# Both low parts of a folded pair on VectorE, and modulation products placed sooner, in the norm and DFT stage of an eight-core Fourier and recurrence block

## The chip, the cores and the metric

The kernel runs on all 8 cores of one Trainium2 chip, as one program in one launch, with no exchange between the cores. Each core owns 256 of the 2048 tokens, and works through all 2048 where the mathematics asks for it. The metric is the device time in microseconds of the slowest core. Weights and activations are float32; a product with float32 accuracy is made of three passes over a high and a low part of each operand.

## The reference, cut to what matters

One layer: a norm of the token rows with a position embedding added, a token mixer with a Fourier branch and a gated recurrence, an output projection, and a squared-ReLU channel mixer. The stage of this document is the first: the norm of all 2048 rows, the modulation vectors, and the real 2-D DFT.

```python
pos = _sincos_2d(rows, GRID_W, D).astype(x.dtype)
xl = _layernorm(x + pos[None], ln_in_g, ln_in_b)
xc = _layernorm(ctx, ln_in_g, ln_in_b)
...
    mod_l = jnp.split((jax.nn.silu(c) @ w_ada[l] + b_ada[l])[:, None, :], N_MOD, axis=-1)
    mod_c = jnp.split(jax.nn.silu(c_ctx) @ w_ada[l] + b_ada[l], N_MOD, axis=-1)
...
    hl = _modulate(xl, mod_l[0], mod_l[1])
    pl = jnp.split(hl @ w_in[l] + b_in[l], PROJ_SPLITS, axis=-1)
...
def _fourier_mix(u):
    B, T, _ = u.shape
    ug = u.astype(jnp.float32).reshape(B, T, FOURIER_GROUPS, FOURIER_GROUP_DIM)
    y = jnp.fft.fft2(ug, axes=(1, 3), norm='ortho').real
    return y.reshape(B, T, FOURIER_WIDTH).astype(u.dtype)
```

## The kernel before, in words

**Tiling.** The 2048 rows are 16 tiles `xt` of 128 rows by 1024 columns. The DFT over positions is taken before the input projection, on the normed rows. Tile k and tile k + 8 make a pair (k = 0 to 7): their sum is the even fold, their difference the odd fold, each of 768 columns (the other 256 columns come later, in four "dft" units). The order of work is the tiles 0, 8, 1, 9, ... so that a pair is complete every second step.

**The joined loop.** Every engine runs its own list of steps i, joined by semaphores. On VectorE (lines 1530 on) a step i adds the row part of the position embedding from a PSUM bank (`add_rows`, L1185), takes the statistics of the tile before (L1194, L1197), and forms a reciprocal (L1201). In odd steps from 5 on it folds a pair (`fold`, L1208, two instructions of 128x768, the odd fold first); in even steps from 6 on it subtracts the high part of the even fold (`fold_low`, L1214). After the last steps it builds the raw halves of the dft units (L1162) and their low parts (L1178). ScalarE normalises the tiles (L903) and makes the high parts (`fold_high`, L912). GpSimd adds the column part of the position embedding (`add_columns`, L1674), takes the low parts of the DFT tables (`dfl`, L1660) and, in the kernel before, the low part of the odd fold in two halves of 384 columns (`fold_low_odd`, L1660 by its helper), and it issues the stores of normed tiles to scratch memory (L1664). Its steps wait for VectorE: an even step for the folds of a pair (`folded`), an odd step for the low part of the even fold (`fold_lo`).

**TensorE.** For each pair and each of its two halves (`par` 0 even, 1 odd) there is one `first_dft`, 12 matmuls (L463 to L465): 16 halves, numbered 2k + par, 0 to 15. The odd half waits for `fold_lo_odd`. Behind a half may stand a `modulation(g)`, and behind the first eight the `position` product of a later tile (L502, L503), for which `add_rows` waits. A modulation product g (0 to 7, L485, 8 matmuls by the trace) takes 128 rows of the modulation weights, two blocks of 512 KB. Two sets of buffers `adar` hold them: SyncE loads those of 0 and 1 among the rows of x, and those of g from 2 on only when product g - 2 is done (L437, `load_modulation`). Product 0 also waits until bank 1 has been read for the seventh tile (`pos_ev` 7).

**What follows.** When half 15 is done, ScalarE and VectorE copy the spectrum from its banks (`first_spectrum`, L916 to L918, L1247 to L1249), TensorE goes on with `last_dft` of unit 0, `mod_columns` (L493), `last_dft` of unit 1 and the transposes (L545); VectorE forms the modulation columns (`first_mods`) when `mod_columns` is done, then the raw half of unit 3 and the low part of unit 2, for which the third `last_dft` waits. The order behind it is a written plan whose steps name the units that they take.

Of the kernel before, what the change touches and what calls it, by code (L numbers as in the profile page):

```python
# [34 lines left out]
KD = D // P  # L35
# [11 lines left out]
FIRST = 768  # L47
NDFT = 2 * (D - FIRST) // P
ADA_UP_TO = 7
ADA_AT = (1, 3, 5, 7, 9, 11, 12, 13)  # L50
STORES = dict(zip(range(12, 26), (8, 9, 2, 3, 10, 4, 11, 5, 12, 6, 13, 7, 14, 15)))
POS_BANKS = (4, 5, 6, 7, 2, 3, 1, 0)
SPECTRUM = (4, 5, 0, 1, 2, 3, 6, 7)
ODD_LOW = "gpsimd"
ACC_LATE = 2
C_U, C_Q, C_V, C_FF, C_FB, C_OG, C_G = 0, BR, 2 * BR, 3 * BR, 4 * BR, 5 * BR, 6 * BR
EARLY, LATER = 0, 1
# [190 lines left out]
def build_program(nc, d):  # L248
# [134 lines left out]
    def fold_buffer(k, par):  # L383
        return 2 * (k % 2) + par
# [36 lines left out]
    with ctx, nc.Block() as block:  # L421
# [38 lines left out]
        def _(pe):  # L460
# [14 lines left out]
            def modulation(g):  # L475

                if g == 0:
                    pe.wait_ge(s["silu_s"], 1)
                    pe.wait_ge(s["pos_ev"], 7)
                for m in range(2):  # L480
                    pe.wait_ge(s["ld_ada"][2 * (g % 2) + m], 16 * (g // 2 + 1))
                for m in range(2):
                    for j in range(2):
                        c = 32 * (2 * m + j)
                        last = nc.tensor.matmul(bank[1][c:c + 32, :], sil[:, g, :], adar[2 * (g % 2) + m][:, j * 512:(j + 1) * 512],  # L485
                                                start=(g == 0), stop=(g == KD - 1))
                    last.then_inc(s["ada_mm"], 1)
# [8 lines left out]
            def position(i):  # L496

                t = ORDER[i]
                if i >= KD:
                    pe.wait_ge(s["pos_ev"], i)  # L500
                out = bank[POS_BANKS[min(i, KD - 1)]]
                nc.tensor.matmul(out[:], pselr[:, t, :], prowh[:], start=True, stop=False)  # L502
                nc.tensor.matmul(out[:], pselr[:, t, :], prowl[:], start=False, stop=True).then_inc(s["pos_mm"], 1)  # L503

            def first_dft(k, par):

                b = fold_buffer(k, par)
                if par == 0:
                    pe.wait_ge(s["dft_lo"], k + 1)
                    pe.wait_ge(s["fold_lo"], k + 1)  # L510
                elif ODD_LOW == "gpsimd":
                    pe.wait_ge(s["fold_lo_odd"], 2 * k + 2)
                else:
                    pe.wait_ge(s["fold_lo_odd"], k + 1)
                for i in (2 * par, 2 * par + 1):
                    tab = (dfh[:, k, i * P:(i + 1) * P], dfl[k][:, i * P:(i + 1) * P])
                    mm3(bank[4 + i][:], tab, (frh[b][:, 0:512], frl[b][:, 0:512]), k == 0, k == KD - 1)
                    last = mm3(bank[2 + par][:, i % 2 * 256:i % 2 * 256 + 256], tab, (frh[b][:, 512:FIRST], frl[b][:, 512:FIRST]),
                               False, k == KD - 1 and i % 2 == 1)
                last.then_inc(s["fold_mm"], 1)  # L520
# [256 lines left out]
            pe.wait_ge(s["pos_ev"], 6)  # L777
            for par in range(2):
                nc.tensor.matmul(bank[2 + par][:], none[:], psel[:, 0:4, :], start=True, stop=False)
            for k in range(KD):  # L780
                for par in range(2):
                    first_dft(k, par)
                    if 2 * k + par in ADA_AT:
                        modulation(ADA_AT.index(2 * k + par))
                    if 2 * k + par + KD < NTT:
                        position(2 * k + par + KD)
            for kind, a, take in plan:
# [49 lines left out]
                elif kind == "out":  # L837
                    k = a[0]
# [303 lines left out]
        def _(dve):  # L1142
# [68 lines left out]
            def fold_low(k):  # L1211
                dve.wait_ge(s["fold_hi"], 2 * k + 2)
                b = fold_buffer(k, 0)
                nc.vector.tensor_tensor(frl[b][:], fr[b][:], frh[b][:].bitcast(F32), ALU.subtract).then_inc(s["fold_lo"], 1)  # L1214
                if ODD_LOW == "vector":
                    b = fold_buffer(k, 1)
# [430 lines left out]
        def _(pool):  # L1647
# [11 lines left out]
            def minus(out, full, hi, sem_):  # L1659
                nc.gpsimd.tensor_tensor(out, full, hi.bitcast(F32), ALU.subtract).then_inc(sem_, 1)  # L1660
# [15 lines left out]
            def fold_low_odd(k, half):  # L1676
                b, c = fold_buffer(k, 1), slice(half * FIRST // 2, (half + 1) * FIRST // 2)
                pool.wait_ge(s["fold_hi"], 2 * k + 1)
                minus(frl[b][:, c], fr[b][:, c], frh[b][:, c], s["fold_lo_odd"])

            add_columns(0)
            for i in range(max(STORES) + 1):
# [6 lines left out]
                if 1 <= i <= KD:  # L1689
                    pool.wait_ge(s["dft_hi"], i)  # L1690
                    minus(dfl[i - 1][:], dfr[i - 1][:], dfh[:, i - 1, :], s["dft_lo"])
                if ODD_LOW == "gpsimd" and 6 <= i < NTT + 6:
                    fold_low_odd((i - 6) // 2, i % 2)
# [149 lines left out]
```

## Time and profile before

| | us |
|---|---|
| median of 3 runs | 801.52 |
| lowest of them | 801.4 |
| the profiled execution, its own time | 800.32 |
| its span on the slowest core (core 3) | 798.5 |
| spans of the other cores | 787.4 to 797.8 |
| start of half 0 / end of half 15 on core 3 | 37.54 / 102.85 |

The span runs from the first to the last instruction; the 1.8 us between it and the execution's time lie around it. All times below are of core 3, from the span's start. In a timeline a row gives start, duration, engine, line and operation; what stands in brackets is idle time of that engine ahead of it and what ended it. A row's end may lie some 0.08 us behind the next row's start, since instructions of one engine overlap at their ends.

### The profile page before, as it was taken

How to read it: one execution, taken by the hardware profiler on the slowest of the kernel's cores; microseconds unless marked ns; L12 is line 12 of the kernel's file. 1: busy time of each engine (PE TensorE's matmuls, PEld its weight loads, DVE VectorE, ACT ScalarE, POOL GpSimd, SP SyncE). 2: the span in 40 equal slices, each digit the busy share in tenths (PEclk: the TensorE clock that was granted, in tenths of full speed). 3: DMA queues.
4: the chain of work that ended last, by engine and by line, in shares of the span. 5: the costliest groups of instructions: out<-in, count | busy, mean ns of one | idle time of the engine just before them, and what ended most of it. 6: DMA issues, size and time to landing. Idle time of an engine off the chain costs nothing. (4 is left out here: it accounts for less than half of the span.)

```text
span 798.5 us, 11195 instructions; the slowest of 8 cores (787.4 to 798.5 us)
## 1 busy us (share of the span) xinstructions
PE 715.5 (90%) x4452; PEld 630.4 (79%) x4452; DVE 504.7 (63%) x644; ACT 383.1 (48%) x599; POOL 278.7 (35%) x176
## 2 busy tenths in 40 slices
PE   3389789999999999999899989998869999999992
PEld 2156587778888989898799989897649899999982
DVE  3989666246356757669957798734694843443437
ACT  4657447563235434543334345442417556555560
POOL 3776522350202202202212535523623433233322
PEclk9999899999999999999999999999988999999997
DMA  8977942476316566564331435428846666666641
GB/s 255 324 224 253 325 152 80 144 244 221 130 56 210 180 186 198 179 208 152 112 106 53 160 106 155 130 85 208 260 139 212 184 185 187 188 186 191 190 143 53
DMA packets 38548, 138.77 MB, mean 174 GB/s; under 512 B 4256, under 2 KB 4256, under 8 KB 38464
## 3 DMA queue, kind: packets, MB, share of 16 engines
q1 hardware_dynamic: 31968, 114.31, 46.0%
q0 software_dynamic: 4560, 16.79, 6.3%
q10 hardware_dynamic: 1968, 6.96, 3.1%
q8 instruction: 35, 0.57, 0.3%
q14 instruction: 17, 0.14, 0.1%
HBM read 129.65 MB, written 8.40 MB: 173 GB/s over the span
## 5 line engine op out<-in xcount | busy, mean ns | idle before, releaser
L1178 DVE TENSOR_TENSOR low<-raw,high 128x1024 fp32r<-128x1024 f32 x104 | 153.0, 1473 | 168.0 <-ACT high L886 166.3
L463 PE MATMUL bank<-xs,high 128*128 128x256 f32 (+1 forms) x736 | 220.3, 299 | 5.6 <-DVE low L1178 3.5
L464 PE MATMUL bank<-xs,high 128*128 128x256 f32 (+1 forms) x736 | 216.8, 295 | 0.0
L465 PE MATMUL bank<-xs,low 128*128 128x256 f32 (+1 forms) x736 | 216.7, 294 | 0.0
L886 ACT CAST high<-raw 128x1024 fp32r<-128x1024 f32 x148 | 155.0, 1048 | 88.0 <-PE bank L465 42.2
L1656 POOL TENSOR_TENSOR low<-raw,high 128x1024 fp32r<-128x1024 f32 x44 | 115.2, 2624 | 137.0 <-ACT high L886 137.0
L463 PEld LDWEIGHTS bank<-xs,high 128*128 128x128 f32 x736 | 142.8, 194 | 11.7 <-DVE low L1178 4.7
L464 PEld LDWEIGHTS bank<-xs,high 128*128 128x128 f32 x736 | 142.7, 194 | 3.8 <-issue 0.2
L465 PEld LDWEIGHTS bank<-xs,low 128*128 128x128 f32 x736 | 142.6, 194 | 2.6
L1660 POOL TENSOR_TENSOR xs<-xf,xs 128x1024 fp32r<-128x1024 f32 x18 | 46.9, 2607 | 175.3 <-ACT xs L947 175.3
L1660 POOL TENSOR_TENSOR gl<-mr,gh 128x256 fp32r<-128x256 f32 x32 | 25.3, 792 | 104.5 <-ACT gh L990 104.4
L463 PE MATMUL bank<-wvh,xs 128*128 128x512 f32 x144 | 57.3, 398 | 0.0
L465 PE MATMUL bank<-wvh,xs 128*128 128x512 f32 x144 | 56.2, 390 | 0.0
L464 PE MATMUL bank<-wvl,xs 128*128 128x512 f32 x144 | 56.1, 389 | 0.0
L463 PE MATMUL bank<-high,gh 128*128 128x512 f32 x128 | 50.4, 394 | 1.5 <-DVE low L1178 0.9
L464 PE MATMUL bank<-low,gh 128*128 128x512 f32 x128 | 50.2, 392 | 0.0
L465 PE MATMUL bank<-high,gl 128*128 128x512 f32 x128 | 49.8, 389 | 0.0
L943 ACT ACTIVATE xf<-bank,shift,scale 128x256 f32<-128x256 f32 x72 | 34.7, 568 | 30.3 <-PE bank L584 30.3
L986 ACT ACTIVATE mr<-bank,small 128x256 f32<-128x256 f32 x32 | 15.2, 474 | 50.7 <-PE bank L465 50.7
L1352 DVE SCALAR_TENSOR_TENSOR acc<-raw,sil,acc 128x1024 f32<-128x1024 f32 x28 | 35.8, 1278 | 3.5 <-DMA raw<-in_w_ada 3.3
L1076 ACT COPY kT<-bank 128x512 f32<-128x512 f32 x18 | 9.8, 589 | 49.6 <-PE bank L634 49.6
L1067 ACT ACTIVATE sneg<-bank,small 128x256 f32<-128x256 f32 x28 | 11.7, 470 | 44.6 <-PE bank L465 44.6
(259 smaller groups left out, 1344.9 us busy)
## 6 DMA issues: line engine op xcount, KB each, us to landing
raw<-in_w SPq DMA_DIRECT2D x64, 512.0 KB, 3.5
raw<-in_w_ada SPq DMA_DIRECT2D x32, 512.0 KB, 5.5
raw<-in_w_later SPq DMA_DIRECT2D x20, 512.0 KB, 6.4
xt<-in_x SPq DMA_DIRECT2D x16, 512.0 KB, 16.9
adar<-in_w_ada SPq DMA_DIRECT2D x16, 512.0 KB, 8.5
raw<-in_wg SPq DMA_DIRECT2D x16, 512.0 KB, 3.5
scratch_xn<-xt POOLq DMA_DIRECT2D x14, 512.0 KB, 10.3
xin<-scratch_xn POOLq DMA_DIRECT2D x7, 1024.0 KB, 6.7
```

The lines of the kernel that those rows point to most:

```text
L463: nc.tensor.matmul(out, w[0], x[0], start=first, stop=False)
L464: nc.tensor.matmul(out, w[0], x[1], start=False, stop=False)
L465: return nc.tensor.matmul(out, w[1], x[0], start=False, stop=last)
L886: nc.scalar.copy(dst, raw[ring.slot[u]][:]).then_inc(s["high_s"], 1)
L943: last = nc.scalar.activation(xf[b][:, k, :], bank[f % 2][:, i * 256:i * 256 + 256], ACT.Identity, bias=shift[:, who, k:k + 1], scale=scal ...
L986: nc.scalar.activation(r[:], bank[n % 2][:, 0:OWN], ACT.Relu, bias=b1[:, n:n + 1]).then_inc(s["m1_ev"], 1)
L1067: last = nc.scalar.activation(sneg[job % 2][:, hh, :], bank[2 + f_fill(j, h) % 2][:, x * 256:x * 256 + 256], ACT.Sigmoid, bias=nfb[:, job, ...
L1076: nc.scalar.copy(kT[:, t, :], bank[6 + t][:]).then_inc(s["kt_ev"], 1)
L1178: nc.vector.tensor_tensor(lo, raw[ring.slot[u]][:], hi.bitcast(F32), ALU.subtract).then_inc(s["low_vector"], 1)
L1352: nc.vector.scalar_tensor_tensor(acc[:], r[:], sil[:, k, 0:1], acc[:], ALU.mult, ALU.add).then_inc(s["acc_done"], 1)
L1656: nc.gpsimd.tensor_tensor(lo, raw[ring.slot[u]][:], hi.bitcast(F32), ALU.subtract).then_inc(s["low_gpsimd"], 1)
L1660: nc.gpsimd.tensor_tensor(out, full, hi.bitcast(F32), ALU.subtract).then_inc(sem_, 1)
```

## The change

`ODD_LOW` is set to "vector": `fold_low` on VectorE then issues a second subtraction of 128x768 behind the first, for the odd fold, and GpSimd's two subtractions of 128x384 for each pair go. The waits of GpSimd's steps stay as they are. `ADA_AT` gives the half behind which each modulation product stands: before 1, 3, 5, 7, 9, 11, 12, 13; now two of them stand ahead of half 0 (written -1) and the others behind 3, 4, 6, 7, 9, 11.

```diff
-ADA_AT = (1, 3, 5, 7, 9, 11, 12, 13)
+ADA_AT = (-1, -1, 3, 4, 6, 7, 9, 11)
...
-ODD_LOW = "gpsimd"
+ODD_LOW = "vector"
...
             for par in range(2):
                 nc.tensor.matmul(bank[2 + par][:], none[:], psel[:, 0:4, :], start=True, stop=False)
+            for g in range(KD):
+                if ADA_AT[g] < 0:
+                    modulation(g)
             for k in range(KD):
                 for par in range(2):
                     first_dft(k, par)
-                    if 2 * k + par in ADA_AT:
-                        modulation(ADA_AT.index(2 * k + par))
+                    for g in range(KD):
+                        if ADA_AT[g] == 2 * k + par:
+                            modulation(g)
```

VectorE in pair 1, before: step 8 and step 9 (`frl_86` is the low part of the even fold of pair 1).

```order
L1185 TENSOR_TENSOR xt<-xt,bank 128x512
L1194 BN_STATS stats<-xt 128x6 x2
L1201 RECIPROCAL inv<-dev 128x2
L1197 BN_AGGR mv<-stats 128x2
L1214 TENSOR_TENSOR frl_86<-fr_82,frh_90 128x768
L1185 TENSOR_TENSOR xt<-xt,bank 128x512
```

The same place on VectorE now (its lines stand four further down in the changed file):

```order
L1189 TENSOR_TENSOR xt<-xt,bank 128x512
L1198 BN_STATS stats<-xt 128x6 x2
L1205 RECIPROCAL inv<-dev 128x2
L1201 BN_AGGR mv<-stats 128x2
L1218 TENSOR_TENSOR frl_86<-fr_82,frh_90 128x768
L1221 TENSOR_TENSOR frl_87<-fr_83,frh_91 128x768
L1189 TENSOR_TENSOR xt<-xt,bank 128x512
```

One instruction more, the low part of the odd fold, stands ahead of the next step's `add_rows`; so it is in all eight pairs. GpSimd at the same place, before (`frl_85` and `frl_87` are the odd folds' low parts of pairs 0 and 1):

```order
L1674 TENSOR_TENSOR xt<-xt,posc 128x512
L1660 TENSOR_TENSOR dfl_78<-dfr_70,dfh 128x512
L1660 TENSOR_TENSOR frl_85<-fr_81,frh_89 128x384
L1674 TENSOR_TENSOR xt<-xt,posc 128x512
L1660 TENSOR_TENSOR dfl_79<-dfr_71,dfh 128x512
L1660 TENSOR_TENSOR frl_87<-fr_83,frh_91 128x384
L1674 TENSOR_TENSOR xt<-xt,posc 128x512
```

And now:

```order
L1678 TENSOR_TENSOR xt<-xt,posc 128x512
L1664 TENSOR_TENSOR dfl_78<-dfr_70,dfh 128x512
L1678 TENSOR_TENSOR xt<-xt,posc 128x512
L1664 TENSOR_TENSOR dfl_79<-dfr_71,dfh 128x512
L1678 TENSOR_TENSOR xt<-xt,posc 128x512 x4
```

The additions `xt<-xt,posc` keep their order and stand closer behind each other; sixteen subtractions are gone from this queue. On TensorE, around halves 12 and 13 of pair 6, the difference (- before, + now; `adar` are the modulation weights):

```order
 L464 MATMUL bank<-frl_84,dfh 128x256
 L465 MATMUL bank<-frh_88,dfl_78 128x256
-L485 MATMUL bank<-adar_102,sil 32x512 x2
-L485 MATMUL bank<-adar_103,sil 32x512 x2
 L463 MATMUL bank<-frh_89,dfh 128x512
 L464 MATMUL bank<-frl_85,dfh 128x512
```

The modulation product that stood between the two halves is gone from there, and so is the one behind half 13; the last one now stands behind half 11.

## Rows read from the trace of the kernel before

**Rows 1.** Busy time in stretches (us, count), granted TensorE clock, DMA share, GB/s.
```profile
60.00:65.00 5.00, 5.00 (x28) 2.93 (x26) 5.00 (x9) 4.02 (x10) 3.14 (x4) 1.00 0.49 175
...
90.00:95.00 5.00, 3.32 (x12) 1.40 (x13) 5.00 (x4) 2.07 (x2) 4.29 (x6) 0.55 1.02 364
95.00:100.00 5.00, 5.00 (x26) 3.56 (x25) 0.08 (x1) 0.61 (x2) 0.00 (x0) 0.77 1.03 404
```
**Rows 2.** Timeline of TensorE, starts of halves 4, 6, 14, 15's end, modulation products.
```profile
58.18 0.47 PE L463 MATMUL bank<-frh,dfh 128*128 128x512 f32 x1 [0.47 <-DVE frl L1214]
...
65.43 0.47 PE L463 MATMUL bank<-frh,dfh 128*128 128x512 f32 x1 [0.30 <-DVE frl L1214]
...
91.68 1.94 PE L485 MATMUL bank<-adar,sil 128*32 128x512 f32 x8 [4.71 <-DMA adar<-in_w_ada]
...
97.55 1.06 PE L485 MATMUL bank<-adar,sil 128*32 128x512 f32 x8
98.54 0.50 PE L463 MATMUL bank<-frh,dfh 128*128 128x512 f32 x1
...
102.73 0.28 PE L465 MATMUL bank<-frh,dfl 128*128 128x256 f32 x1
...
110.72 0.35 PE L463 MATMUL bank<-dfh,high 128*128 128x256 f32 x1 [0.65 <-DVE low L1178]
```
**Rows 3.** Timeline of VectorE, one pair: steps 11 and 12.
```profile
57.96 0.67 DVE L1185 TENSOR_TENSOR xt<-xt,bank 128x512 f32<-128x512 f32 x1
...
59.99 2.13 DVE L1208 SCALAR_TENSOR_TENSOR fr<-xt,small 128x768 f32<-128x768 f32 x2
62.05 0.67 DVE L1185 TENSOR_TENSOR xt<-xt,bank 128x512 f32<-128x512 f32 x1
...
64.08 1.20 DVE L1214 TENSOR_TENSOR frl<-fr,frh 128x768 fp32r<-128x768 f32 x1
65.23 0.69 DVE L1185 TENSOR_TENSOR xt<-xt,bank 128x512 f32<-128x512 f32 x1
```
**Rows 4.** Timeline of VectorE, pair 1's low part and the step behind it.
```profile
45.64 3.15 DVE L1214 TENSOR_TENSOR frl<-fr,frh 128x768 fp32r<-128x768 f32 x1
50.94 0.69 DVE L1185 TENSOR_TENSOR xt<-xt,bank 128x512 f32<-128x512 f32 x1 [2.15 <-PE bank L503]
...
52.98 1.90 DVE L1208 SCALAR_TENSOR_TENSOR fr<-xt,small 128x768 f32<-128x768 f32 x2
```
**Rows 5.** Timeline of GpSimd beside them; the last row is the view of tile frl.
```profile
45.74 1.27 POOL L1660 TENSOR_TENSOR dfl<-dfr,dfh 128x512 fp32r<-128x512 f32 x1
46.98 0.99 POOL L1660 TENSOR_TENSOR frl<-fr,frh 128x384 fp32r<-128x384 f32 x1
48.87 1.27 POOL L1674 TENSOR_TENSOR xt<-xt,posc 128x512 f32<-128x512 f32 x1 [0.90 <-DVE frl L1214]
...
L1660 POOL TENSOR_TENSOR frl<-fr,frh x16: 991/1008/1965, 36.5 to 89.7; 128x384 fp32r<-128x384 f32 x16
```
**Rows 6.** Tile adar, issues from 66 to 74, then from 74 to 79 us.
```profile
DMA to landing us min/median/max: 5.7/7.3/8.9
...
L437 SPq DMA_DIRECT2D adar<-in_w_ada x2: 328/380/431, 78.2 to 78.6; - x2
...
DMA to landing us min/median/max: 8.0/10.5/13.0
```
**Rows 7.** Timeline of VectorE, end of the stage.
```profile
76.35 1.28 DVE L1194 BATCH_NORM_STATS2 stats<-xt 128x6 f32<-128x512 f32 x2
...
77.89 1.20 DVE L1214 TENSOR_TENSOR frl<-fr,frh 128x768 fp32r<-128x768 f32 x1
...
87.86 1.75 DVE L1214 TENSOR_TENSOR frl<-fr,frh 128x768 fp32r<-128x768 f32 x1
...
103.05 0.69 DVE L1247 COPY zf<-bank 128x512 f32<-128x512 f32 x1 [7.97 <-PE bank L465]
...
106.36 0.26 DVE L1231 TENSOR_TENSOR mc<-bank,small 128x16 f32<-128x16 f32 x2 [1.43 <-PE bank L493]
```

## The prediction

> **What bounds the kernel now.** I read the page with its slices first (the span stands in the table above), then the busy times in stretches of the first 110 us, then the timelines of TensorE, VectorE and GpSimd there, and last the issues of the modulation weights. Up to about 80 us VectorE sets the pace: it is busy 5.00 of 5 us at 60 to 65 [rows 1], and TensorE waits a little for its low part once a pair (0.47, 0.30) [rows 2]. Two neighbouring even halves start 7.25 us apart, so TensorE has 6.95 us of work in a pair and VectorE 7.27 (57.96 to 65.23) [rows 3]: nearly balanced. The end of the stage is bound otherwise. VectorE's last even low part starts at 87.86 [rows 7], but half 15 ends at 102.85, 0.12 behind the start of its last matmul (102.73) [rows 2]. Between them stands the modulation product behind half 12: it waited 4.71 us for a weight load issued at 78.2 and 78.6, which took up to 13.0 us [rows 2, 6]. At 90 to 95 and 95 to 100 the granted clock was 0.55 and 0.77 [rows 1], so part of the work behind that wait ran at 1.2 GHz and not at 2.4: that product took 1.94 us, the next one 1.06 [rows 2]. VectorE meanwhile waited 7.97 us for half 15 [rows 7]. So the place where the end is set is a transfer, and beside it VectorE has some 8 us to spare.
>
> **The modulation products.** Their number stays 8, so TensorE's work does not change. Products 0 and 1 move ahead of half 0. At half clock they cost 2 x 1.94 = 3.9 us [rows 2] from the moment when the seventh tile's rows are added, a step's statistics and a low part (together about 2.8 us) ahead of half 0's 37.54, so from 34.7 to 38.6: half 0 starts 1.1 us late. This is covered, as half 1 has then no GpSimd part to wait for. With it loads 2 and 3 are issued near 36.7 and 38.6, and every later load goes out behind a product that stands earlier. By the steps below half 6 can start near 65.1; with 2.3 for it and 1.0 for product 4, load 6 is issued near 68.5, where it was 78.2 before, and load 7 near 72.5. The nearest landings are 8.9 us (issued between 66 and 74) and 13.0 us (issued between 74 and 79) [rows 6]. I take 9 and keep 13: load 6 then lands at 77.5 (to 81.5), and product 6 stands behind half 9, which ends near 78.5. The 4.71 us wait is gone, or up to 3 us of it stays at another place. The SyncE queue keeps its order; its first projection weight stands behind load 7 and goes out sooner with it.
>
> **The odd low part on VectorE.** Eight instructions more. Alone one takes 3.15 - 1.27 - 0.99 = 0.89 us: the row of 3.15 had GpSimd's two subtractions of 1.27 and 0.99 beside it all the time [rows 4, 5], and lengthened by about their sum. With the overlap of neighbours I count 0.82 from start to start. What goes is GpSimd's share in VectorE's steady pair: the even low part took 1.15 from start to start (64.08 to 65.23) and comes to 0.82, the folds took 2.06 (59.99 to 62.05) [rows 3] and come to 1.82 (1.90 alone, less the overlap) [rows 4]. What comes is a new collision. GpSimd's odd step waits for the even low part and starts its `add_columns` 0.08 us behind its end (48.87) [rows 4, 5]. Before, VectorE then stood in `add_rows` and the statistics, which do not lengthen beside GpSimd (0.67 to 0.69 in every row) [rows 3, 4]. Now the odd low part runs there. By the row of 3.15 it lengthens by the whole 1.27, about 1.2 net. That price is bounded by 0 (GpSimd gives way) and 1.27. It holds for pairs 0 to 3, the last with tiles left to add.
>
> The Trainium skill (SBUF — State Buffer, Who interferes with whom) says that an instruction of VectorE with two SBUF inputs contends with a GpSimd instruction that reads SBUF, and that whoever issues first keeps the shared port while the other blocks. The first half agrees with the trace. The second would let the odd low part, which starts first, pass unhindered; but the row of 3.15 started at 45.64, 0.10 us ahead of GpSimd's 45.74, and was the one that lengthened. By the page the sum would be some 3.6 us lower.
>
> **The stage, step by step.** A step without folds takes 2.03 (57.96 to 59.99) [rows 3]. Pair 1 now: even low part from 45.64, 0.82, with `dfl` (1.27) still beside it, to 47.7; odd low part 0.82 + 1.2 to 49.7. `add_rows` of step 9 starts there instead of 50.94: its wait of 2.15 for a position product [rows 4] goes, because half 1 no longer waits for GpSimd. Then, with starts of steps: 9 at 49.7; 10 at 49.7 + 2.03 + 1.82 = 53.5; 11 at 53.5 + 2.03 + 0.82 + 2.0 = 58.4 (57.96 before); 13 at 58.4 + 8.7 = 67.1 (65.23 before); 15 at 67.1 + 7.5 = 74.6, as pair 4 has no collision. Folds of pair 5 end at 78.5, where they ended at 76.35; statistics take 1.54 (76.35 to 77.89) [rows 7], the even low part is ready at 80.9, the odd one at 81.7. The last folds keep their distances, with 0.8 more a pair and less idling between: the last even low part is ready at about 90.2, the odd one at 91.0.
>
> TensorE: two halves took 4.3 us (98.54 to 102.85) [rows 2]. Half 10 starts at 80.9. From there stand six halves and one product: 6 x 2.16 + 1.0 = 14.0, end at 94.9. From the other side, the last even low part at 90.2 + 4.3 = 94.5. The two agree; I take 94.9 for the end of half 15, against 102.85: 8.0 us sooner. Behind it VectorE must still do two raw halves and two low parts of 128x1024 (by 0.89 for 768 columns an estimate of 1.2 each, 4.7 in all) before the spectrum copies: it is free at 95.7, 0.7 us late. The next wait, 1.43 us for the modulation columns [rows 7], takes that up, and the 0.65 us wait of the third `last_dft` [rows 2] stays as it is. What follows is chained by semaphores and moves with it; nothing there has a time of its own, and the four projection weights are issued sooner.
>
> **Sum.** 800.32 - 8.0 = 792.3 for the profiled execution. All eight cores run the same program, so I take core 3's gain for the slowest one. The median of the runs stands 1.2 above the profiled execution, so 793.5.
>
> **The rivals.**
> - GpSimd gives way at the collision, 0 instead of 1.2 in three pairs. For it: one of its subtractions took 1.965 where the least took 0.991 [rows 5], so it can be the one that is held. Half 10 starts at 77.3, half 15 ends at 91.3: 11.6 us gained, 789.9. Against it: the row of 3.15. (The Trainium skill's SBUF page, cited above, speaks for this one.)
> - VectorE loses more: pair 0's odd low part also meets `add_columns` and `dfl` (2 x 1.27 = 2.5, not in my sum), and late loads or further collisions give 1.5 more. End at 98.9: 4 us gained, 797.5. For it: pair 1's row did lengthen by 2.3; against it: GpSimd issues two DMAs just then, and later has one addition a step.
> - The wait only goes elsewhere: load 6 late, TensorE's idle time grows in each pair, the chain behind the stage was covered by something I do not see. 801.5, no change.
> - Slower. Place: TensorE from half 8 on. A pair of VectorE is 8.7 us against 6.95 of TensorE's work, so TensorE idles 1.7 to 2.2 us a pair where it idled 0.4; if the granted clock falls for that, as it fell around the 4.71 us wait, halves take 4.0 (91.68 + 1.94 to 97.55) [rows 2]. From 73.9: 8 x 4.0 + 2 x 1.9 = 35.8, end at 109.7, 6.9 us lost: 808.4. It decides when the idling lowers the clock for four halves or more (1.9 us each). Against it: waits of 0.47 and 0.30 left the clock at 1.00, and none near 2 us is seen there, so it is open.
>
> **How the numbers follow.** Forecast 0.58 (791 to 796 with a load of 13 us or a collision more or less); GpSimd gives way 0.14; VectorE loses more 0.15; no change 0.07; slower 0.06. The range leaves out the slowest case and the end of the fastest: 788 to 801. Two per cent is about what a measurement of this kernel can tell from no change, 16 us: below 785.5 I see only a gain later in the kernel (0.04), above 817.5 a low clock over the whole stage (0.02).
>
> **What would show it.** In the new profile: no wait for `adar` above 1 us behind half 9; `add_rows` of step 9 without its wait; odd low parts near 2.1 us in pairs 1 to 3 and near 0.9 in pairs 4 to 7; granted clock 1.00 from 60 to 95; half 15 ended at 93 to 97. Wrong it would be if half 15 ends behind 99, if even and odd low parts all take 0.9, or if the 8 us are there at 110 us and gone at the span's end.

## The result, and the profile after

The changed kernel takes 797.06 us (median of 14 runs) against 800.2 (median of 10) for the kernel before on the same chip: ratio 0.9956, 95% interval 0.9939 to 0.9974. It is 3.2 us faster by the medians, 3.5 by the ratio; forecast were 8.0. The time lies inside the range given, the sign is right, and the size is less than half of what was said. Some executions of any kernel run longer with half of the chip's cores at a lower granted clock; medians and ratios here leave them out, and e5 to e8, which met hardly any others, have no ratio and are read by the stage alone, also on cores 0 to 3, which held the higher clock.

The page of the profiled execution is now of core 1.

```profile
span 793.9 us, 11187 instructions; the slowest of 8 cores (783.5 to 793.9 us)
```

The ends of half 15 (start of the next product, of `last_dft`), core by core, read from the eight timelines of TensorE:

| core | 0 | 1 | 2 | 3 | 4 | 5 | 6 | 7 | mean |
|---|---|---|---|---|---|---|---|---|---|
| before | 99.9 | 102.3 | 101.1 | 102.9 | 98.5 | 101.0 | 99.7 | 99.0 | 100.5 |
| after | 97.1 | 96.4 | 97.1 | 94.7 | 95.8 | 97.7 | 96.6 | 96.1 | 96.4 |

Core 3 ends it at 94.73, where the prediction said 94.9, and gained 8.1. The mean core gained 4.1, and the time shows 3.2 to 3.5. The reader is to see two things: the prediction's number came out on the core that stood worst before, and even there its terms were wrong and cancelled.

TensorE on core 1, modulation products 0 to 4 and 7 (a timeline):

```profile
30.66 1.94 PE L485 MATMUL bank<-adar,sil 128*32 128x512 f32 x8 [1.94 <-DVE xt L1189]
33.64 1.94 PE L485 MATMUL bank<-adar,sil 128*32 128x512 f32 x8 [1.05 <-DMA adar<-in_w_ada]
...
54.94 1.94 PE L485 MATMUL bank<-adar,sil 128*32 128x512 f32 x8 [6.19 <-DMA adar<-in_w_ada]
...
62.09 1.59 PE L485 MATMUL bank<-adar,sil 128*32 128x512 f32 x8
...
69.81 1.06 PE L485 MATMUL bank<-adar,sil 128*32 128x512 f32 x8
...
86.64 1.07 PE L485 MATMUL bank<-adar,sil 128*32 128x512 f32 x8
```

The 4.71 us wait behind half 12 [rows 2] is gone. Product 2, behind half 3, now waits 6.19 for its weights, and the position product for step 11 stands behind it in TensorE's queue. So VectorE waits (its timeline on core 1; the second row is step 11, the third step 12):

```profile
50.81 0.95 DVE L1221 TENSOR_TENSOR frl<-fr,frh 128x768 fp32r<-128x768 f32 x1
58.13 0.69 DVE L1189 TENSOR_TENSOR xt<-xt,bank 128x512 f32<-128x512 f32 x1 [6.37 <-PE bank L503]
...
64.45 0.69 DVE L1189 TENSOR_TENSOR xt<-xt,bank 128x512 f32<-128x512 f32 x1 [2.37 <-PE bank L503]
```

The second wait of 2.37 goes with the clock. The stretches of core 1 (columns as in [rows 1]: the stretch and its length, busy us and count of TensorE, its weight loads, VectorE, ScalarE and GpSimd, then the granted clock as a share of 2.4 GHz, the DMA share and GB/s):

```profile
50.00:55.00 5.00, 0.06 (x4) 0.09 (x8) 1.76 (x3) 1.75 (x4) 1.91 (x1) 0.80 0.99 335
55.00:60.00 5.00, 5.00 (x16) 2.40 (x17) 1.87 (x4) 0.00 (x0) 0.00 (x0) 0.50 0.51 166
60.00:65.00 5.00, 5.00 (x21) 2.71 (x20) 2.63 (x6) 3.21 (x6) 1.78 (x2) 0.68 0.35 130
65.00:70.00 5.00, 4.74 (x28) 3.58 (x31) 5.00 (x11) 1.76 (x4) 2.45 (x2) 1.00 0.75 276
```

TensorE stood still from 50 to 55 and then worked at a granted clock of 0.50, that is 1.2 GHz, and 0.68, until it was back at 2.4 GHz behind 65. From product 2 to product 3 took 7.15 us there (54.94 to 62.09); the same work took 3.95 at full clock in e9_stores_and_ctx (below, 50.72 to 54.67). Together VectorE, which has the most work here, loses 6.37 + 2.37 = 8.7 us; over the eight cores the two waits add up to 5.4 (core 3) to 10.1, 8.1 on the mean core. Why the load was late shows in the tile `adar`, issues from 33 to 38 us on core 3 (load 2 and load 3), and in the tile `xt`, issues from 27 to 29 us (the last two x rows):

```profile
L437 SPq DMA_DIRECT2D adar<-in_w_ada x4: 328/387/782, 35.9 to 37.5; - x4
...
DMA to landing us min/median/max: 16.5/18.1/19.1
```
```profile
L440 SPq DMA_DIRECT2D xt<-in_x x2: 1301/1310/1320, 26.5 to 27.8; - x2
...
DMA to landing us min/median/max: 22.4/22.6/22.8
```

The last x rows, issued at 27.8, have landed by 50.6, up to 22.8 us later; load 2, issued at 35.9, lands from 52.4 on, behind them. Load 4 on the same core, issued at 56.3 and 56.6 into emptier queues, lands in 3.6 to 4.5 us.

### The profile page after: what moved, and what is told of

The parts are those of the page before. It is cut to its first block and busy times, and to the rows that moved or that the text cites. A ratio compares the mean times of both kernels' runs of the same rounds, so it can differ in the third digit from the quotient of the medians.

```text
span 793.9 us, 11187 instructions; the slowest of 8 cores (783.5 to 793.9 us)
## 1 busy us (share of the span) xinstructions
PE 717.7 (90%) x4452; PEld 631.4 (80%) x4452; DVE 500.4 (63%) x652; ACT 382.9 (48%) x599; POOL 259.2 (33%) x160
## 5 line engine op out<-in xcount | busy, mean ns | idle before, releaser
L1182 DVE TENSOR_TENSOR low<-raw,high 128x1024 fp32r<-128x1024 f32 x104 | 149.7, 1441 | 168.5 <-ACT high L890 166.9
L1678 POOL TENSOR_TENSOR xt<-xt,posc 128x512 f32<-128x512 f32 x16 | 22.3, 1394 | 34.1 <-DVE fr L1212 17.1
```

What stands on the lines that cost most here:

```text
L1182: nc.vector.tensor_tensor(lo, raw[ring.slot[u]][:], hi.bitcast(F32), ALU.subtract).then_inc(s["low_vector"], 1)
L1678: nc.gpsimd.tensor_tensor(cols, cols, posc[:], ALU.add).then_inc(s["added"], 1)
```

## The experiments

Theory A: the missing half is the wait of product 2 for its weights, whose load meets full queues. Rival B: VectorE's eight subtractions more are what it costs. Rival C: what the stage gains is lost again later. Ratios are to the kernel before in the same group of runs; "mean end" is the end of half 15 over the eight cores of the profiled execution. The groups (e1 to e4, e5 to e8, e9 to e12) ran on different chips: the kernel before took 808.7 us beside e1 to e4 and 800.9 beside e9 to e12. Its only profile is the one above, and a mean end is of one execution; the same kernel gave 96.4 and 96.7 (e5_again), another 89.3 and 88.4 (e7, e9), so less than 1 us is not read.

| run | ratio (95% interval) | mean end, us |
|---|---|---|
| changed kernel | 0.9956 (0.9939 to 0.9974) | 96.4 |
| e1_low_only | 1.0002 (0.9976 to 1.0027) | 98.1 |
| e2_place_only | 0.9957 (0.9928 to 0.9985) | 96.6 |
| e3_products_later | 0.9989 (0.9960 to 1.0019) | 96.6 |
| e4_ctx_later | 0.9942 (0.9914 to 0.9971) | 94.2 |
| e5_again | - | 96.7 |
| e6_no_loads | - | 88.5 |
| e7_stores_later | - | 89.3 |
| e8_three_sets | - | 90.0 |
| e9_stores_and_ctx | 0.9860 (0.9828 to 0.9893) | 88.4 |
| e10_stores_only | 0.9942 (0.9919 to 0.9965) | 97.2 |
| e11_stores_ctx_gpsimd_low | 0.9865 (0.9840 to 0.9891) | 89.9 |

**One part alone.**

```diff
 # e1_low_only, against the kernel before
-ODD_LOW = "gpsimd"
+ODD_LOW = "vector"
```

> Only the odd low parts go to VectorE; the modulation products stay where they were before. Theory A (what ate half of the gain is the wait of modulation product 2, behind half 3, for its weights, whose load was issued into a queue still full of x rows; the subtraction on VectorE costs nearly nothing): the late wait behind half 12 stays, VectorE still waits several us for half 15, so no change: 0.998 to 1.002 of before, half 15 ends within 1.5 us of before. Rival B (eight subtractions of 0.95 us on a full VectorE cost what is missing): the last low part and half 15 come 3 to 4 us later, 1.004.

1.0002: no change. On core 3 VectorE still waits 8.5 us for half 15, and the late wait for weights is still there, now at product 7, behind half 13 (core 3):

```profile
91.29 1.94 PE L485 MATMUL bank<-adar,sil 128*32 128x512 f32 x8 [4.90 <-DMA adar<-in_w_ada]
```

Rival B, which said 1.004 and a half 15 that comes 3 to 4 us later, is out by this run. One figure missed: the mean end of 98.1 is 2.4 us sooner than in the profile before, not within 1.5, and the time shows none of it. Whether the part alone brings that in the stage, or the other chip does, stays open.

```diff
 # e2_place_only, against the changed kernel
-ODD_LOW = "vector"
+ODD_LOW = "gpsimd"
```

> Only the places of the modulation products change; the odd low parts stay on GpSimd. Theory A: product 2 waits 4 to 8 us behind half 3 as in the changed kernel, the late wait is gone, 0.995 to 0.998 of before. Rival B: without the eight subtractions on VectorE the whole forecast gain shows, 0.990.

0.9957, the ratio of the whole change. By the times, all that the change gained came from the places of the products; the rival's 0.990 is not in the interval. Product 2 waits 0.8 to 5.8 us on the eight cores here, where 4 to 8 were expected.

**Moving the waiting product.**

```diff
 # e3_products_later, against the changed kernel
-ADA_AT = (-1, -1, 3, 4, 6, 7, 9, 11)
+ADA_AT = (-1, -1, 5, 6, 7, 8, 9, 11)
```

> The changed kernel with products 2 to 5 behind halves 5, 6, 7, 8 instead of 3, 4, 6, 7 (0 and 1 still ahead of half 0, 6 and 7 behind 9 and 11). Theory A: product 2 meets its weights already landed, add_rows of step 11 loses its wait of 4 to 6 us, half 15 ends 5 to 8 us sooner than in the changed kernel: 0.986 to 0.991 of before. Rival B: VectorE's own work bounds the stage, half 15 ends within 1.5 us of the changed kernel, 0.995 to 0.997.

Theory A missed: 0.9989, and the mean end stayed at 96.6. That is the half 15 that rival B named, and B's 0.997 is in the interval too, but its reason is not what the rows show: TensorE waits for weights. TensorE on core 2 (products 2 to 7):

```profile
59.48 1.06 PE L485 MATMUL bank<-adar,sil 128*32 128x512 f32 x8
63.42 1.07 PE L485 MATMUL bank<-adar,sil 128*32 128x512 f32 x8
68.82 1.06 PE L485 MATMUL bank<-adar,sil 128*32 128x512 f32 x8 [1.39 <-DMA adar<-in_w_ada]
74.67 1.06 PE L485 MATMUL bank<-adar,sil 128*32 128x512 f32 x8 [1.83 <-DMA adar<-in_w_ada]
80.87 1.07 PE L485 MATMUL bank<-adar,sil 128*32 128x512 f32 x8 [2.82 <-DMA adar<-in_w_ada]
88.27 1.07 PE L485 MATMUL bank<-adar,sil 128*32 128x512 f32 x8 [1.95 <-DMA adar<-in_w_ada]
```

Product 2 does not wait any more, as theory A said. But load 4 goes out only behind product 2, and so every later load is late: four waits, 8.0 us in all on this core, 4.4 to 6.0 on the others. Theory A was right about the wait and wrong to think it the only one; the loads form a chain, each waiting for the product two before it, and the chain as a whole runs through full queues. I widened it: the weights' transfers, through what else is in the queues, set the stage.

**Taking other transfers out of the way.**

```diff
 # e4_ctx_later, against the changed kernel (GpSimd's loop)
-                if i == 6:
+                if i == 12:
                     pool.dma_start(xin[:], d["ctx"].rearrange("(t p) n -> p t n", p=P)).then_inc(s["ld_ctx"], 16)
```

> The changed kernel with the loads of the context rows (1 MB) and of a bias (256 KB) issued by GpSimd in step 12 instead of step 6. Theory A with the transfers themselves as the limit: load 2 lands 3 to 4 us sooner (1.25 MB at some 330 GB/s), product 2 waits that much less, 0.991 to 0.994 of before. If only the order in SyncE's queue behind the x rows counts, load 2 lands within 1 us of the changed kernel's and the ratio stays at 0.995 to 0.997. Rival B: also 0.995 to 0.997, but with load 2 landing sooner.

0.9942 and a mean end of 94.2, 2.4 sooner than e2_place_only and e3_products_later in the same group. The tile `adar` on core 3, issues from 34 to 42 us (loads 2 and 3), then from 60 to 66 us (load 6) and from 66 to 71 us (load 7):

```profile
L437 SPq DMA_DIRECT2D adar<-in_w_ada x4: 327/426/580, 36.2 to 37.9; - x4
...
DMA to landing us min/median/max: 12.9/14.0/16.3
...
L437 SPq DMA_DIRECT2D adar<-in_w_ada x2: 328/532/737, 64.0 to 64.3; - x2
...
DMA to landing us min/median/max: 9.6/10.9/12.2
...
L437 SPq DMA_DIRECT2D adar<-in_w_ada x2: 328/379/430, 67.9 to 68.3; - x2
...
DMA to landing us min/median/max: 11.8/13.6/15.4
```

Loads 2 and 3 land some 3 us sooner after their issue than in the changed kernel on this core, as the variant with the bytes had it, and product 2 does not wait there (up to 2.7 us on others). But a wait of 3.83 for product 6 comes in its place behind half 9, 3.5 to 6.1 over the cores: load 6 now takes up to 12.2 us and load 7 15.4, where load 6 took 4.1 to 5.6 in the changed kernel, issued at 69.3. That it is the stores that these loads meet is what the next edit tests.

```diff
 # e7_stores_later, against e4_ctx_later; e9_stores_and_ctx is the same kernel
-STORES = dict(zip(range(12, 26), (8, 9, 2, 3, 10, 4, 11, 5, 12, 6, 13, 7, 14, 15)))
+STORES = dict(zip(range(18, 32), (8, 9, 2, 3, 10, 4, 11, 5, 12, 6, 13, 7, 14, 15)))
```

> The changed kernel with the context loads in step 12 (as in e4_ctx_later) and the fourteen stores of normed rows six steps later (steps 18 to 31 instead of 12 to 25). Theory A with the queues' fill as the cause: loads 6 and 7 land in 4 to 7 us instead of 10 to 15, the wait behind half 9 that e4_ctx_later showed goes, half 15 ends 2 to 4 us sooner than there, 0.989 to 0.992 of before. If the stores are not what these loads meet, the landing stays at 10 us or more and the ratio at 0.994.

> The kernel of e7_stores_later once more, to have its ratio beside the two variants. Theory A: half 15 ends at 88 to 91 us on the mean core, 0.985 to 0.990 of before. Rival C (what is gained in the stage is lost again later): 0.993 to 0.997 although half 15 ends at 88 to 91.

e7_stores_later ends half 15 at 89.3, 4.9 sooner than e4_ctx_later where 2 to 4 were expected; on cores 0 to 3 alone it is 3.8 (89.6 against 93.4), across two groups. So two other transfers hold this chain, the context rows at its start and the stores at its end. e9_stores_and_ctx has 88.4 and 0.9860: 12.1 us less than before at the end of half 15, 11.2 by the ratio (1.4% of 801) at the end of the kernel. Rival C is out for a gain of this size; steps of 1 to 3 us in the stage are too small for the times to tell. This version beats both kernels: 788.9 us against 800.9 for the kernel before in its group. On its core 2, TensorE's products 2 to 7, then the tile `adar`, issues from 62 to 70 us (loads 6 and 7):

```profile
50.72 1.06 PE L485 MATMUL bank<-adar,sil 128*32 128x512 f32 x8 [1.17 <-DMA adar<-in_w_ada]
54.67 1.07 PE L485 MATMUL bank<-adar,sil 128*32 128x512 f32 x8
...
61.85 1.07 PE L485 MATMUL bank<-adar,sil 128*32 128x512 f32 x8
65.79 1.06 PE L485 MATMUL bank<-adar,sil 128*32 128x512 f32 x8
71.82 1.06 PE L485 MATMUL bank<-adar,sil 128*32 128x512 f32 x8
...
78.68 1.07 PE L485 MATMUL bank<-adar,sil 128*32 128x512 f32 x8
```
```profile
L437 SPq DMA_DIRECT2D adar<-in_w_ada x4: 327/380/433, 63.0 to 67.3; - x4
...
DMA to landing us min/median/max: 6.0/6.9/7.7
```

One wait of 1.17 is left (product 2 waits 1.0 to 2.0 on the eight cores), none of these products ran at half clock, and loads 6 and 7, which took up to 16.3 us on this core in e4_ctx_later, land in 7.7. Loads 2 and 3 still take 14.6 to 17.6 us here, behind the x rows; no run moved those.

```diff
 # e10_stores_only, against the changed kernel
-STORES = dict(zip(range(12, 26), (8, 9, 2, 3, 10, 4, 11, 5, 12, 6, 13, 7, 14, 15)))
+STORES = dict(zip(range(18, 32), (8, 9, 2, 3, 10, 4, 11, 5, 12, 6, 13, 7, 14, 15)))
```

> The changed kernel with the stores six steps later and the context loads in step 6, where they were. Theory A (each of the two clears one wait): product 2 waits 3 to 8 us again, the loads of products 6 and 7 land in under 8 us, half 15 ends at 92 to 95 on the mean core, 0.990 to 0.994. If the stores alone did it: half 15 at 88 to 91, as with both.

0.9942, just above what was expected, and the mean end is 97.2: a miss, no sooner than in the changed kernel. Product 2 waits 3.4 to 8.6 us, loads 4 to 7 land in 3.5 to 6.8, and while it sets the pace the later loads have time to spare, so clearing the queues for them brings nothing in the stage. (That the ratio came out 0.1% lower than 0.9956 lies within the two intervals.) From 0.9956 each edit alone leads to 0.9942, both to 0.9860: one alone leaves the other wait to set the pace.

**The same cause from two other sides.**

```diff
 # e5_again: the changed kernel, no edit
 # e6_no_loads, against the changed kernel
-            for g in range(2, KD):
-                load_modulation(g)
...
-                    pe.wait_ge(s["ld_ada"][2 * (g % 2) + m], 16 * (g // 2 + 1))
+                    pe.wait_ge(s["ld_ada"][2 * (g % 2) + m], 16)
```

> The changed kernel once more, on the chip of this group of runs, as the measure for the other three. Theory A and B alike: 0.9935 to 0.998 of before; product 2 waits 3 to 9 us on every core, half 15 ends at 94 to 98 us.

> Left out: the loads of modulation weights 2 to 7; the products use the blocks of 0 and 1 again, so that 6 MB less are moved and no product waits behind its predecessor but one. Theory A (the weights' transfers, first that of product 2, hold the stage): half 15 ends at 86 to 90 us on the mean core, 6 to 9 us sooner than in the changed kernel, 0.984 to 0.989 of before. Rival B (VectorE's own work with eight subtractions more bounds the stage): within 1.5 us of the changed kernel. Rival C (a gain in this stage is lost again later): half 15 ends early, but the ratio stays at 0.995.

e5_again has half 15 end at 96.7, as the changed kernel had 96.4. e6_no_loads leaves out the loads of weights 2 to 7, so it is a measure and not a version. It ends half 15 at 88.5, 8.2 us sooner (8.3 on cores 0 to 3 alone), with no wait for `adar` on any core behind half 0 and, on seven cores, no wait of VectorE for a position product. This is the floor that VectorE's own work sets, and e9_stores_and_ctx (88.4) reaches it with all the work done. Rival B is out a second time.

```diff
 # e8_three_sets, against e4_ctx_later
-NACC, NADA = 2, 4
+NACC, NADA = 2, 6
...
-ADA_AT = (-1, -1, 3, 4, 6, 7, 9, 11)
+ADA_AT = (-1, -1, 3, 5, 6, 7, 9, 11)
...
-                if g >= 2:
-                    sp.wait_ge(s["ada_mm"], 2 * (g - 1))
+                if g >= 3:
+                    sp.wait_ge(s["ada_mm"], 2 * (g - 2))
```

> The changed kernel with a third set of buffers for the modulation weights (in space of the weight ring that is idle then), so that load g waits for product g - 3 instead of g - 2, the context loads in step 12, and product 3 behind half 5 instead of 4. Theory A: load 2 goes out right behind the last x rows and lands near 52, the later loads meet no product waiting: waits for them below 2 us in all, half 15 ends at 88 to 92 on the mean core, 0.987 to 0.991. Rival B: 0.995.

90.0 on the mean core, in the range. Seven cores wait 3.0 us or less for weights, core 7 6.4 (1.9 or less and 5.6 behind half 0, where below 2 was expected). With the context loads out of the way, a looser chain does nearly what moving the stores does.

**What the odd low part is worth with the transfers out of the way.**

```diff
 # e11_stores_ctx_gpsimd_low, against e9_stores_and_ctx
-ODD_LOW = "vector"
+ODD_LOW = "gpsimd"
```

> e9_stores_and_ctx with the odd low parts back on GpSimd: what the first part of the change is worth where no transfer holds the stage. From the steps of VectorE: per pair 0.34 + 0.23 us of GpSimd's share come back and 0.87 of the odd low part go, so VectorE's work alone says 0.3 us sooner a pair with GpSimd, 2 to 3 us over eight; against it half 1 waits for GpSimd and add_rows of step 9 for it, 2 to 4 us. Theory A: half 15 within 2 us of e9_stores_and_ctx, ratio within 0.003. Rival: without the part the whole gain is gone, half 15 at 94 or later.

0.9865 against 0.9860, mean end 89.9 against 88.4: at most 1.5 us, and nothing that the times can tell.

**Who is held when VectorE and GpSimd meet.** In the changed kernel an odd low part beside an addition of GpSimd took 0.95 us. VectorE and GpSimd on core 1, pair 2:

```profile
49.99 0.90 DVE L1218 TENSOR_TENSOR frl<-fr,frh 128x768 fp32r<-128x768 f32 x1
50.81 0.95 DVE L1221 TENSOR_TENSOR frl<-fr,frh 128x768 fp32r<-128x768 f32 x1
```
```profile
48.11 1.29 POOL L1678 TENSOR_TENSOR xt<-xt,posc 128x512 f32<-128x512 f32 x1 [2.78 <-DVE fr L1212]
50.97 1.91 POOL L1678 TENSOR_TENSOR xt<-xt,posc 128x512 f32<-128x512 f32 x1 [1.57 <-DVE frl L1218]
```

GpSimd started 0.16 us behind VectorE and was the one that lengthened, by 0.62. To see the other order, GpSimd was let go early:

```diff
 # e12_no_odd_wait, against the changed kernel (GpSimd's loop)
-                elif i % 2 and 7 <= i <= NTT + 5:
-                    pool.wait_ge(s["fold_lo"], (i - 7) // 2 + 1)
```

> The changed kernel without GpSimd's wait for the even low part in odd steps (it only paces), so that GpSimd's second addition in a pair is already running when VectorE starts the even low part. If the engine that starts first keeps on and the other is held: the even low parts of pairs 1 to 3 take 1.2 to 1.6 us where they took 0.90, the odd ones stay at 0.95, and GpSimd's additions stay at 1.27 to 1.29 where one of two took 1.9. If VectorE always goes first (GpSimd always gives way): low parts stay at 0.90 and 0.95, the additions lengthen. If GpSimd always goes first, as the prediction had it, the odd ones would have lengthened already in the changed kernel.

A single time of 802.87 and a mean end of 96.7, which is the changed kernel's; it was made for the rows. VectorE and then GpSimd on core 3, pairs 1 and 2:

```profile
41.69 1.40 DVE L1218 TENSOR_TENSOR frl<-fr,frh 128x768 fp32r<-128x768 f32 x1
43.02 2.03 DVE L1221 TENSOR_TENSOR frl<-fr,frh 128x768 fp32r<-128x768 f32 x1
...
50.85 1.43 DVE L1218 TENSOR_TENSOR frl<-fr,frh 128x768 fp32r<-128x768 f32 x1
52.21 0.94 DVE L1221 TENSOR_TENSOR frl<-fr,frh 128x768 fp32r<-128x768 f32 x1
```
```profile
40.99 1.28 POOL L1664 TENSOR_TENSOR dfl<-dfr,dfh 128x512 fp32r<-128x512 f32 x1
42.24 1.99 POOL L1678 TENSOR_TENSOR xt<-xt,posc 128x512 f32<-128x512 f32 x1
48.98 2.49 POOL L1678 TENSOR_TENSOR xt<-xt,posc 128x512 f32<-128x512 f32 x2 [4.75 <-DVE fr L1212]
```

Pair 2 is as expected: GpSimd's two additions ran at full speed from 48.98 to 51.47, and the even low part, started at 50.85 inside them, took 1.43 instead of 0.90. Pair 1 goes beyond it: GpSimd's addition started at 42.24 inside the even low part and took 1.99, to 44.23; the odd low part, started at 43.02 behind the even one, took 2.03 instead of 0.95. So the engine that had to wait got its turn when the other's instruction ended, although that other had its next one ready. The expectation had the odd ones stay at 0.95; in pair 1 it missed.

## Why the prediction was right or wrong

- **The late wait goes: right.** Nothing waits behind half 12. Behind half 9 product 6 waits 0.78 and 0.52 us on two cores, not at all on six.
- **The loads: the step that failed.** "I take 9 and keep 13" was worked out for loads 6 and 7 alone. Loads 2 and 3 were "issued near 36.7 and 38.6" (35.9 to 37.5 on core 3), but no landing was set against the end of half 3. The loads took 16.5 to 19.1 us there, up to 23.7 on other cores, and product 2 waited 3.8 to 8.5 us on the eight cores; VectorE lost 8.7 on core 1 and 8.1 on the mean core, for the clock fell too. The landings of 9 and 13 were read from stretches where the queues were filled otherwise. e6_no_loads puts the size of this step at 8 us. Without it the stage ends 12 us sooner than before, near the 11.6 that the rival "GpSimd gives way" had.
- **The collision, 1.2 us in three pairs: not paid.** It was the rival "GpSimd gives way" that happened: odd low parts take 0.94 to 0.95 in every pair, where the prediction had named near 2.1 in pairs 1 to 3 as its sign. The row of 3.15 [rows 4] had been misread, for the want of one more row of the same timeline of GpSimd in the kernel before:

```profile
44.51 1.27 POOL L1674 TENSOR_TENSOR xt<-xt,posc 128x512 f32<-128x512 f32 x1
```

GpSimd was in that addition until 45.78, so it was there first; VectorE's low part began at 45.64 and had to wait, through the two subtractions that GpSimd ran back to back behind it [rows 5], and then did its own work: 3.15. The prediction set only 45.64 against 45.74 and concluded that the one who starts first is held. In the changed kernel the odd low part starts first, in a free moment, and takes 0.95. The Trainium skill (SBUF — State Buffer, "Who interferes with whom") says that whoever issues first keeps the port and the other blocks. With the missing row the trace agrees up to 45.78, and so do 0.95 beside 1.91 and 1.43 beside 2.49 for two: the row of 3.15 was no reason to expect that an odd low part that starts first would be held. At 45.78 and 47.0 the row does differ from the rule: by it VectorE, which had waited since 45.64, came next, but GpSimd's two subtractions went first, and the measurement decides. In e12_no_odd_wait GpSimd lost its turn at 42.24. Why it kept it in one case and lost it in the other stays open.
- **Core 3's number, 94.9 against 94.73: luck, errors that cancel.** The collisions were not paid: 3 x 1.2 = 3.6 us. And pair 1 started sooner than the 45.64 that the prediction kept from before. VectorE on core 3, the folds of pair 0 before, then the same and the even low part of pair 1 now:

```profile
39.35 4.33 DVE L1208 SCALAR_TENSOR_TENSOR fr<-xt,small 128x768 f32<-128x768 f32 x2
...
39.38 2.21 DVE L1212 SCALAR_TENSOR_TENSOR fr<-xt,small 128x768 f32<-128x768 f32 x2
...
43.54 1.46 DVE L1218 TENSOR_TENSOR frl<-fr,frh 128x768 fp32r<-128x768 f32 x1
```

The folds took 2.1 us less, with GpSimd's subtraction gone and its addition and `dfl` done sooner, and pair 1 came 2.1 sooner (pair 0's new odd low part took 0.9 of that back, and this core was 0.9 ahead in its steps before). Against 3.6 + 2.1 = 5.7 us stand VectorE's two waits on this core, 3.98 behind product 2 and 1.40 for the next position product, 5.4 in all, which were not foreseen.
- **"I take core 3's gain for the slowest one": failed.** Core 3 was the latest of all before (102.9) and gained 8.1; the mean gained 4.1. The cores are through half 3 between 48.2 and 50.9 us and have load 2 between 54.2 and 57.2; core 3, through at 50.4 and with its load soonest, waits least, and core 5, through at 48.7, waits 8.5. In these two profiles the time goes with the mean core and not with core 3: behind half 15 they take 692.7 (before) and 693.2 us on the mean core, so what the stage gains is kept, and the slowest core is now core 1, which ends half 15 at the mean (96.4) and has the longest rest, 697.5. That the gain is lost later, rival C, is out by this too.
- **Smaller steps.** The wait of `add_rows` of step 9 went, as said. On core 1 steps 9 and 10 do not wait, but step 11 does, 6.37. VectorE's 1.43 us wait for the modulation columns became 0.60, so VectorE's longer tail was taken up there, and the 0.65 us of the third `last_dft` stayed: both as said. The odd low part takes 0.94 to 0.95, against 0.89. Half 0 on core 3 starts at 36.98, not at 38.6.
- **Granted clock 1.00 from 60 to 95: wrong, in a small way.** On core 3 it was 0.96 from 60 to 65 and 1.00 behind it, but 0.50 from 55 to 60; on core 1 0.50 and 0.68 from 55 to 65. The mechanism of the slower rival came for about two halves only, behind one wait of 6.19, and at the place where product 2 waited. The idling in each pair, which that rival feared, did not come: from 64 to 95 us TensorE on core 1 waits for VectorE 0.26 us once and 1.42 once, and neither lowered the clock.
- **The forecast.** The sign and the range held; of the chances, those for "late loads" lay too low. The rival that had them, "VectorE loses more", gave 797.5, but mostly by collisions on VectorE, which did not come; its late loads shared 1.5 us with further collisions. One term decided the size: a load's wait at half 3, set at nothing, and worth 3.8 to 8.5 us for TensorE and 8.1 for VectorE on the mean core.

## What to carry to other kernels

A load that is issued sooner may land no sooner, behind what is already in the queues (16 to 24 us here): for every load that a change moves, set its landing against the moment when it is needed, with a landing time from the stretch where it now falls and not from where it was. Where two waits stand in one chain, removing one shows little (0.9942 for either, from 0.9956) and removing both shows the gain (0.9860). Do the sum for the middle core as well as for the slowest one, and before reading who held whom, look at what the "later" engine was doing when the "first" one started.

## What the hardware showed that was not expected

- The landing time of a load of one size varied by a factor of four or more within one stage: on core 1 20.4 to 21.8 us for loads 2 and 3 with the x rows and `ctx` in the queues, 3.6 to 5.7 us for a later one issued at 57 us; and for loads 6 and 7 on core 2 up to 16.3 us with the stores there and 7.7 with the stores moved away.
- VectorE and GpSimd can take turns at the boundary of an instruction (1.99 us for GpSimd's addition, 2.03 for VectorE's low part behind it), or one can keep its place through two (3.15).
- After one wait of 6.19 us TensorE's granted clock was 0.50, 1.2 GHz, and it was back at 1.00 only behind 65 us; VectorE had another wait of 2.37. A wait of 1.42 us later in the stage left the clock at 1.00.
